# Mixture-of-experts layer: three of eight parts of the gate and up product made of rounded pieces, with single buffers for the down weights' pieces

### Which function is being tuned?

```python
# D_MODEL = 1024, D_EXPERT = 256, MOE_BLOCK = 128, N_EXPERTS = 32, TOP_K = 2
def expert_block(args):
    xblk, e = args                      # 128 tokens x 1024
    hmid = jax.nn.silu(xblk @ e_gate[e]) * (xblk @ e_up[e])
    return hmid @ e_down[e]
yb = lax.map(expert_block, (xb, block_expert)).reshape(cap, D)
```

### What was edited?

Parts 0 to 2 of the eight parts of the gate and up product are made of three float32r matmuls each. For this ScalarE rounds those parts of the rows (as it copies them from PSUM) and of the weights of the block after next, and VectorE subtracts to get the remainders of both. The pieces of the gate and up weights lie in a single buffer, and so now do the pieces of the down weights. New semaphore bases are taken from semaphores of earlier stages.

```diff
@@ experts()
-        xT = sb("xT", [P, 2, KD, P])
+        xT = sb("xT", [P, 2, KD - SPLIT, P])
+        xh, xl = sb("xT_high", [P, 2, SPLIT, P], F32R), sb("xT_low", [P, 2, SPLIT, P], F32R)
+        wuh, wul = sb("wgu_high", [P, 2, SPLIT, F], F32R), sb("wgu_low", [P, 2, SPLIT, F], F32R)
-        wdh, wdl = sb("wd_high", [P, 2, FK, D], F32R), sb("wd_low", [P, 2, FK, D], F32R)
+        wdh, wdl = sb("wd_high", [P, FK, D], F32R), sb("wd_low", [P, FK, D], F32R)
...
@@ tensor
             def turn(n, u, i):
+                pe.wait_ge(row_low, ROW_LOW + n)
...
                 pe.wait_ge(hm, n + 1)
-                for k in range(KD):
-                    last = pe.matmul(ps_h[:, u % 2].rearrange("p a f -> p (a f)"), xT[:, u % 2, k], w[:, u, :, k], start=(k == 0), stop=(k == KD - 1))
+                pe.wait_ge(row_low, ROW_LOW + n + 1)
+                pe.wait_ge(up_low, UP_LOW + n + 1)
+                out = ps_h[:, u % 2].rearrange("p a f -> p (a f)")
+                for k in range(SPLIT):
+                    pe.matmul(out, xh[:, u % 2, k], wuh[:, :, k], start=(k == 0), stop=False)
+                    pe.matmul(out, xh[:, u % 2, k], wul[:, :, k], start=False, stop=False)
+                    last = pe.matmul(out, xl[:, u % 2, k], wuh[:, :, k], start=False, stop=False)
+                last.then_inc(split_read, 1)
+                for k in range(SPLIT, KD):
+                    last = pe.matmul(out, xT[:, u % 2, k - SPLIT], w[:, u, :, k], start=False, stop=(k == KD - 1))
                 last.then_inc(mm, 1)
...
@@ scalar
-                for hf in range(2):
-                    c = slice(hf * KD // 2, (hf + 1) * KD // 2)
-                    act.activation(xT[:, u % 2, c], ps_x[:, c], ACT.Copy).then_inc(xt, 1)
+                act.activation(xh[:, u % 2], ps_x[:, 0:SPLIT], ACT.Copy).then_inc(xt, 1)
+                act.activation(xT[:, u % 2], ps_x[:, SPLIT:], ACT.Copy).then_inc(xt, 1)
+
+            def up_rounded(n, u, i):
+                act.wait_ge(split_read, SPLIT_READ + n)
+                act.wait_ge(wgu[u], 32 * i)
+                act.activation(wuh[:, :, :], w[:, u, :, 0:SPLIT], ACT.Copy).then_inc(up_high, 1)
...
                 for k in range(FK):
-                    act.activation(wdh[:, u % 2, k], wd[:, u, k], ACT.Copy).then_inc(wd_high, 1)
+                    act.activation(wdh[:, k], wd[:, u, k], ACT.Copy).then_inc(wd_high, 1)
+                if ahead:
+                    up_rounded(n + 2, (u + 2) % DEPTH_W, i + (u + 2) // DEPTH_W)
 
             def run(lo, hi):
+                up_rounded(lo, 0, turns(lo))
                 take_x(lo, 0)
+                up_rounded(lo + 1, 1, turns(lo))
...
@@ vector
+            def row_remainder(n, u):
+                v.wait_ge(xt, 2 * n + 4)
+                v.tensor_tensor(xl[:, u % 2], ps_x[:, 0:SPLIT], xh[:, u % 2].bitcast(F32), ALU.subtract).then_inc(row_low, 1)
+
+            def up_remainder(n, u):
+                v.wait_ge(up_high, UP_HIGH + n + 1)
+                v.tensor_tensor(wul[:, :, :], w[:, u, :, 0:SPLIT], wuh[:, :, :].bitcast(F32), ALU.subtract).then_inc(up_low, 1)
...
             def run(lo, hi):
+                up_remainder(lo, 0)
+                row_remainder(lo, 0)
+                up_remainder(lo + 1, 1)
                 hidden(lo, 0)
+                row_remainder(lo + 1, 1)
                 remainders(lo, 0)
+                up_remainder(lo + 2, 2)
                 last_turn = hi // DEPTH_W - 1
                 with v.Fori(lo // DEPTH_W, last_turn) as i:
                     for u in range(1, DEPTH_W + 1):
                         n = i * DEPTH_W + u
                         hidden(n, u % DEPTH_W)
+                        row_remainder(n + 1, (u + 1) % DEPTH_W)
                         take_y(n - 1, (u - 1) % DEPTH_W, i * 2 + (u - 1) // 2 + 1)
                         remainders(n, u % DEPTH_W)
+                        up_remainder(n + 2, (u + 2) % DEPTH_W)
```

More of the change, by code:

```diff
@@ L134, in norm_and_turn @@
     PER = NB // GROUPS
+    t["input_sems"] = (loaded, 48), (own, 5 + GROUPS)
     t["norm_sems"] = (squared, 1 + (NB + 1) + GROUPS), (scaled, 1 + NB + 1), (turned, 2 + NB + 1)
@@ L1222, in merge @@
     SPENT_LD, SPENT = 16 * (ALL // 2), ALL
+    t["merge_sems"] = (ah_done, 4 * (RD // P)), (al_done, 4 * (RD // P))
     HALF = SEQ // 2
@@ L1633, in experts @@
     (wd_high, WD_HIGH), (wd_low, WD_LOW), (hid_low, HID_LOW) = t["norm_sems"]
+    (up_high, UP_HIGH), (up_low, UP_LOW) = t["merge_sems"]
+    (row_low, ROW_LOW), (split_read, SPLIT_READ) = t["input_sems"]
+    SPLIT = 3
     FK = F // P
@@ L1805, in down @@
                     for k in range(FK):
-                        pe.matmul(ps_y[:, c], hT[:, u % 2, k], wdh[:, u % 2, k, c], start=(k == 0), stop=False)
-                        pe.matmul(ps_y[:, c], hT[:, u % 2, k], wdl[:, u % 2, k, c], start=False, stop=False)
-                        last = pe.matmul(ps_y[:, c], hTl[:, u % 2, k], wdh[:, u % 2, k, c], start=False, stop=(k == FK - 1))
+                        pe.matmul(ps_y[:, c], hT[:, u % 2, k], wdh[:, k, c], start=(k == 0), stop=False)
+                        pe.matmul(ps_y[:, c], hT[:, u % 2, k], wdl[:, k, c], start=False, stop=False)
+                        last = pe.matmul(ps_y[:, c], hTl[:, u % 2, k], wdh[:, k, c], start=False, stop=(k == FK - 1))
                 last.then_inc(dm, 1)
@@ L1841, in take_x, with body @@
                 act.wait_ge(mm, n + 1)
-                for hf in range(2):
-                    c = slice(hf * KD // 2, (hf + 1) * KD // 2)
-                    act.activation(xT[:, u % 2, c], ps_x[:, c], ACT.Copy).then_inc(xt, 1)
+                act.activation(xh[:, u % 2], ps_x[:, 0:SPLIT], ACT.Copy).then_inc(xt, 1)
[4 more added lines that the diff above has]
+                act.activation(wuh[:, :, :], w[:, u, :, 0:SPLIT], ACT.Copy).then_inc(up_high, 1)
             act.sem_inc(mm, 2)
             act.sem_inc(hc, 1)
-            def body(n, u, i, more=True):
+            def body(n, u, i, more=True, ahead=True):
                 act.wait_ge(mm, n + 3)
@@ L1869, in run @@
                 for n in range(hi - DEPTH_W, hi):
-                    body(n, n % DEPTH_W, turns(n), n + 1 < hi)
+                    body(n, n % DEPTH_W, turns(n), n + 1 < hi, n + 2 < hi)
             both(act, run)
@@ L1941, in remainders @@
                 v.wait_ge(wd_high, WD_HIGH + FK * (n + 1))
-                v.tensor_tensor(wdl[:, u % 2], wd[:, u], wdh[:, u % 2].bitcast(F32), ALU.subtract).then_inc(wd_low, 1)
+                v.tensor_tensor(wdl[:, :, :], wd[:, u], wdh[:, :, :].bitcast(F32), ALU.subtract).then_inc(wd_low, 1)
             def run(lo, hi):
+                up_remainder(lo, 0)
+                row_remainder(lo, 0)
+                up_remainder(lo + 1, 1)
                 hidden(lo, 0)
+                row_remainder(lo + 1, 1)
                 remainders(lo, 0)
+                up_remainder(lo + 2, 2)
                 last_turn = hi // DEPTH_W - 1
@@ L1951, in run @@
                         hidden(n, u % DEPTH_W)
+                        row_remainder(n + 1, (u + 1) % DEPTH_W)
                         take_y(n - 1, (u - 1) % DEPTH_W, i * 2 + (u - 1) // 2 + 1)
                         remainders(n, u % DEPTH_W)
+                        up_remainder(n + 2, (u + 2) % DEPTH_W)
                 for n in range(last_turn * DEPTH_W + 1, hi):
                     hidden(n, n % DEPTH_W)
+                    if n + 1 < hi:
+                        row_remainder(n + 1, (n + 1) % DEPTH_W)
                     take_y(n - 1, (n - 1) % DEPTH_W, (n - 1) // 2 + 1)
                     remainders(n, n % DEPTH_W)
+                    if n + 2 < hi:
+                        up_remainder(n + 2, (n + 2) % DEPTH_W)
                 take_y(hi - 1, (hi - 1) % DEPTH_W, (hi - 1) // 2 + 1)
```

### What does the profiler show before the change?

How to read it: one execution, slowest core, us unless ns; L and a number is a source line. 1 busy time by engine, 2 the same in 40 slices (tenths; PEclk the granted TensorE clock), 3 DMA queues, 4 the chain that set the end, 5 groups by cost and what they waited for, 6 DMA issues and landing times. The chain is left out here.

```text
span 1662.1 us, 30539 instructions
## 1 busy us (share of the span) xinstructions
PE 1436.2 (86%) x12046; PEld 1120.8 (67%) x12046; DVE 758.5 (46%) x1463; ACT 601.5 (36%) x1178; POOL 71.0 (4%) x94
## 2 busy tenths in 40 slices
PE   2799999999947888878888879989939999999956
PEld 2799999888836766666666657868834666655532
DVE  3423333101046666566666636445634444444435
ACT  6211111211124645655665453214412333333314
POOL 0000000000001001101100100000110000000011
PEclk9899999999968899999899799989969999999978
DMA  3211111233111453255147305524449999999946
GB/s 129 60 49 50 38 57 51 76 101 101 63 49 30 102 130 82 49 130 125 43 93 165 68 24 181 202 70 156 192 195 418 390 390 392 388 393 390 391 168 244
DMA packets 230988, 267.00 MB, mean 161 GB/s; under 512 B 147552, under 2 KB 193248, under 8 KB 217584
## 3 DMA queue, kind: packets, MB, share of 16 engines
q1 hardware_dynamic: 226288, 248.86, 44.4%
q0 software_dynamic: 4608, 16.78, 2.6%
HBM read 185.92 MB, written 79.69 MB: 160 GB/s over the span
## 5 line engine op out<-in xcount | busy, mean ns | idle before, releaser
L344 PE MATMUL proj_ps<-xh,wh 128*128 128x348 f32 (+1 forms) x736 | 255.7, 347 | 8.0 <-DVE wl L400 8.0
L344 PE MATMUL proj_ps<-xh,wl 128*128 128x348 f32 (+1 forms) x736 | 255.8, 348 | 0.0
L344 PE MATMUL proj_ps<-xl,wh 128*128 128x348 f32 (+1 forms) x736 | 255.7, 347 | 0.0
L1788 PE MATMUL hh_ps<-w_gu,xT 128*128 128x512 f32 x512 | 228.5, 600 | 3.2 <-DMA w_gu<-in_e_up 3.2
L400 DVE TENSOR_TENSOR wl<-w_in_sb,wh 128x1024 fp32r<-128x1024 f32 x36 | 44.0, 1226 | 292.5 <-ACT wh L362 292.5
L1788 PEld LDWEIGHTS hh_ps<-w_gu,xT 128*128 128x128 f32 x512 | 96.3, 193 | 112.9 <-issue 109.2
L344 PEld LDWEIGHTS proj_ps<-xh,wh 128*128 128x128 f32 x736 | 138.8, 189 | 19.5 <-DVE wl L400 8.4
L344 PEld LDWEIGHTS proj_ps<-xh,wl 128*128 128x128 f32 x736 | 138.9, 189 | 11.3
L344 PEld LDWEIGHTS proj_ps<-xl,wh 128*128 128x128 f32 x736 | 139.0, 189 | 10.8
L368 ACT ACTIVATE raw<-proj_ps 128x1044 f32<-128x1044 f32 x20 | 20.9, 1046 | 194.0 <-PE proj_ps L344 194.0
L1942 DVE TENSOR_TENSOR wd_low<-w_dn,wd_high 128x2048 fp32r<-128x2048 f32 x32 | 73.4, 2292 | 28.3 <-ACT wd_high L1862 28.3
(11 more groups left out here) (334 smaller groups left out, 2597.7 us busy)
## 6 DMA issues: line engine op xcount, KB each, us to landing
w_gu<-in_e_gate SPq DMA_DIRECT2D x32, 1024.0 KB, 7.3
w_gu<-in_e_up SPq DMA_DIRECT2D x32, 1024.0 KB, 9.8
w_dn<-in_e_down SPq DMA_DIRECT2D x32, 1024.0 KB, 12.1
x_slots<-cT SPq DMA_DIRECT2D x48, 512.0 KB, 7.0
w_in_sb<-in_w_in SPq DMA_DIRECT2D x36, 512.0 KB, 4.0
xr<-x_slots SPq DMA_DIRECT2D x32, 512.0 KB, 13.2
y_rows<-y SPq DMA_DIRECT2D x32, 512.0 KB, 12.6
bias<-in_c_bias SPq DMA_DIRECT2D x8, 1088.0 KB, 5.9
```

The lines of the kernel that those rows point to most:

```text
L344: last = pe.matmul(ps[:, u, g, 0:width], a[:, u, k], b[:, k, at:at + width], start=(k == 0 and a is wh and b is xh), stop=(k == KD - 1 and ...
L1788: last = pe.matmul(ps_h[:, u % 2].rearrange("p a f -> p (a f)"), xT[:, u % 2, k], w[:, u, :, k], start=(k == 0), stop=(k == KD - 1))
```

### How fast was the old version?

| | |
|---|---|
| median of 3 runs | 1660.4 us (1656.0 to 1661.2) |
| the profiled execution: time, span | 1664.63 us, 1662.1 us |
| mean granted TensorE clock | 0.933 |
| busy in the span: TensorE, VectorE, ScalarE | 1436.2, 758.5, 601.5 us |
| L1788, gate and up matmuls | 512 passes, 228.5 us, mean 600 ns |
| L1862, rounding of down weights, ScalarE, 128x1024 | 64 of 1048 ns |
| L1942, their remainder, VectorE, 128x2048 | 32 of 2292 ns |
| DMA over the span | 267.00 MB, mean 161 GB/s |

### Faster or slower?

The kernel needs nearly the same time, 0.28% less.

The changed kernel takes 1655.96 us (median of 20 runs, 1650.2 to 1660.44) against 1660.31 us for the kernel before (20 runs, 1656.0 to 1666.28). The ratio is 0.9972, with a 95% interval of 0.9961 to 0.9983: about 4.5 us faster, 3 to 6.5 by the interval. The profiled execution has a span of 1654.4 us.

The account below looks back on a forecast made before the run. The prediction took TensorE to bound the expert loop, with transfers perhaps setting the pace in its last third. 16 us won in 30 steps, less 9.5 at the start and 2 for transfers, made about 4.5 us won: 1656 us, 1648 to 1666.

Parts of the forecast that it names:

- The gain in the loop: Expert loop on TensorE: three parts in rounded passes save about 0.55 us a step, 16 us over 30 steps.
- ScalarE and VectorE keep up: Expert loop: ScalarE gains about 1.5 us, VectorE about 1.7 and 0.5 us; pieces are ready before TensorE needs them.
- The single buffers of the down pieces: Expert loop: they add no wait, since ScalarE already waits for the turn that follows the down product.
- The late start: Start of the expert stage: subtractions behind the destination tables put the first product near 1259, the loop about 9.5 us later.
- The transfers: Expert loop: queue never empty at 390 GB/s, 410 asked for; transfers may set the pace in the last third, costing 2 us.
- the drained queue: Start of the expert stage: the late start drains the DMA queue, which gives the loop a reserve; no size given.
- The way to slower: Expert loop: transfers hold 390 GB/s, nothing is won, the start's loss stands, 1670 us; chance of slower 0.20.

### Why was the prediction right in its time, and which of its terms were not?

The main cause of the outcome: in the even part of the expert loop TensorE is the limit (it never waits there, before or after) and saves 0.49 us a step, 14.7 us in all, but the stage starts 10.7 us later, because the new subtractions for the first block stand on VectorE behind the destination tables. With only these two subtractions put ahead of the tables, the kernel took 1644.5 us, a ratio of 0.9915 to the kernel before where the change as made has 0.9972, and the third product started 30.8 us after the first turn of rows, as before the change (30.7).

- **The gain in the loop.** The prediction took 0.55 us a step from three parts, by passes every 0.22 us, and 16 us from 30 steps. The step went from 10.75 to 10.26 us, and 30 steps gave 14.7 us. The mechanism was right, the size was not. The product itself got only 0.41 us shorter: the first of its nine rounded passes takes 0.32 us, and the others follow every 0.23. The down product of the kernel before shows the same distances; the prediction took 0.22 from two of its rows and had no term for the first pass. The other 0.08 us, which it did not foresee, come from a next product that starts sooner after the turn of the hidden values (0.14 us where it was 0.22). One part alone gave 0.18 us a step, three gave 0.49. The Trainium skill says in FP8 and Floating Point Precision, "TensorE Precision Notes", that true float32 takes four passes through the array; the trace comes near that, with 0.86 us for a float32 part, 3.7 times the 0.23 us from one rounded pass to the next.
- **ScalarE and VectorE keep up.** The prediction gave the new rounding 1.5 us and the subtractions 1.7 and 0.5 us, and expected no wait of TensorE in the loop. The trace has 1.47, 1.75 and 0.56 us, and TensorE has no wait in the loop. The single buffers of the down pieces added none either.
- **The late start.** The prediction put the first product near 1259 us and the loop 9.5 us later. The first product started at 1258.12, and the loop 10.7 us later. The place of the loss was right. How 14 us at the first product become 9.5 at the loop was not worked out, so that this came near is in part luck; measured, 3.3 of the 14.0 us were made up, mainly because the kernel before also waited there, behind the tables (3.02 us), and its second product then took 2.2 us longer. With the kernel before made to wait for the tables ahead of its first product, and nothing else changed, the loop came 8.3 us later and the kernel took 1668.4 us, a ratio of 1.0063 with an interval of 1.0043 to 1.0084, which is 7 to 14 us. Its step stayed at 10.75 us, so what the loop starts late by is lost in full.
- **The transfers: this step failed.** The prediction took 2 us off because the queue was never empty at 390 GB/s and the loop would ask for 410, and it held the drained queue to be a reserve that the loop lives on. The cost is nil. The changed kernel moved 408 GB/s with the same 9.6 us from issue to landing, and with the two subtractions put ahead of the tables, where the queue never ran dry, the step was 10.26 us all the same. With half of the gate and up product left out the transfers gave 423 GB/s, or 9.92 us a step. The 390 GB/s was what TensorE asked for, 4.19 MB every 10.75 us, and not what the transfers could give. The trace of the kernel before held a sign of this: at the start of the stage, from 1240 to 1280 us, it moved 417 GB/s (the last figure of the row; the two ahead of it are the granted clock and the DMA share):
```profile
1240.00:1280.00 40.00, 33.76 (x104) 18.75 (x105) 16.54 (x38) 10.05 (x17) 0.00 (x0) 0.85 1.02 417
```

The terms as measured are 14.7 - 10.7 - 0 = 4.0 us, as predicted 16 - 9.5 - 2 = 4.5 us. The time came out as forecast because the overrated gain and the underrated start, 2.5 us together, were nearly covered by the 2 us taken off for transfers. That it came within 0.1 us of the median is luck. The way to slower that the prediction named, transfers held at 390 GB/s with only the start's loss left, did not occur, for the same reason.

### What carries over to other kernels?

- When a change gives a loop more inputs, look at where the first iteration's inputs stand in each engine's order of work. Here two subtractions of 2.3 us together, put behind 8 us of tables that the product does not need, cost three quarters of a gain of 14.7 us.
- Such a change has a fixed cost at the start and a gain for each step: one part of eight lost 5 us, three parts won 4.6. Put the fixed cost beside steps times gain before choosing how much to convert.
- A DMA queue that is never empty is no proof that transfers are the limit. Look for waits on them and for landing times that grow, or take work off the other engine and see what the transfers then give. Here 0.34 us a step are left between 10.26 and the 9.92 of the transfers; by an estimate from 0.49 us for three parts, two more parts would use that up. No run tried it.

### What was not expected of the hardware?

The share of the DMA engines does not tell how much room is left: it was 100.4% at 390 GB/s, 101.2% at 408 and 101.6% at 423. What told the limit was the landing time of a weight, 9.6 us at the first two and 18.3 us at the third; with the two subtractions ahead of the tables, at 409 GB/s, it was 10.2. The Trainium skill, Perfetto Trace Analysis, section "Identifying the Most-Contended Engine", calls the occupancy of the DMA engines misleading and has one go by HBM utilization, that is by throughput; these three rows agree. The Trainium skill gives in Perfetto Trace Analysis, section "Roofline", about 435 GB/s as the bound of the 16 engines for a core that is active alone; the 423 GB/s measured with half of the product left out lies 3% below it.
